# Gathering the rows before the layer norm's weights, seeding the residual on VectorE, and a fifth small expert, in a two-layer mixture-of-experts kernel

**Trace summary.** How to read it: one execution, slowest core, us unless ns; L and a number is a source line. 1 busy time by engine, 2 the same in 40 slices (tenths; PEclk the granted TensorE clock), 3 DMA queues, 4 the chain that set the end, 5 groups by cost and what they waited for, 6 DMA issues and landing times.

```text
span 843.4 us, 11341 instructions
## 1 busy us (share of the span) xinstructions
PE 798.5 (95%) x4571; PEld 467.2 (55%) x4571; DVE 278.4 (33%) x788; ACT 183.0 (22%) x453; POOL 59.1 (7%) x47
## 2 busy tenths in 40 slices
PE   4999999999999999999979999989899999999984
PEld 3888558864653444344448768654554434443542
DVE  0555775463531121121215113441651121111124
ACT  1333331431300110111112224642311101101112
POOL 1002220011100000000004100000210000000001
PEclk9999999999999999999999999989999999999997
DMA  9952252254879999999999640206979999999992
GB/s 304 385 212 101 99 200 96 105 234 168 347 281 391 409 388 360 426 418 424 418 392 382 224 181 2 99 26 250 423 294 397 389 408 352 425 414 426 422 408 105
DMA packets 53267, 248.47 MB, mean 295 GB/s; under 512 B 5080, under 2 KB 8032, under 8 KB 45024
## 3 DMA queue, kind: packets, MB, share of 16 engines
q1 hardware_dynamic: 47872, 241.18, 72.5%
q0 software_dynamic: 1456, 5.26, 1.8%
q10 hardware_dynamic: 3888, 1.31, 0.7%
HBM read 246.67 MB, written 1.06 MB: 294 GB/s over the span
## 4 chain that ended last, share of the span: by engine, by line
PE 83%; DVE 6%; DMA 6%; ACT 2%; issue 1%; ACTq 1%; POOL 0%; POOLq 0%; DVEq 0%
PE bank L966 18%; PE bank L641 17%; PE bank L1002 10%; PE bank L945 6%; DMA arena<-in_moe_w_down 6%; PE bank L1011 4%; PE bank L888 3%; PE bank L1271 3%; PE bank L613 2%; PE bank L870 2%; PE bank L960 2%; PE bank L1257 2%; PE bank L650 2%; PE bank L1223 1%; DVE arena L1797 1%
## 5 line engine op out<-in xcount | busy, mean ns | idle before, releaser
L1322 ACT ACTIVATE arena<-bank 128x512 f32<-128x512 f32 (+7 forms) x158 | 72.4, 463 | 491.1 <-PE bank L966 145.9
L966 PE MATMUL bank<-arena 128*64 128x512 f32 x704 | 155.3, 594 | 0.0
L641 PE MATMUL bank<-xT,arena 128*128 128x256 f32 x640 | 145.7, 386 | 1.1 <-DVE xT L1694 1.0
L641 PEld LDWEIGHTS bank<-xT,arena 128*128 128x128 f32 x640 | 122.3, 193 | 19.9 <-issue 3.2
L966 PEld LDWEIGHTS bank<-arena 128*64 128x64 f32 x704 | 49.7, 137 | 95.6 <-issue 95.3
L1002 PE MATMUL bank<-arena 128*64 128x512 f32 x340 | 78.6, 596 | 0.0
L2097 DVE COPY arena<-bank 64x512 f32<-64x512 f32 x24 | 16.7, 694 | 134.4 <-PE bank L1002 134.4
L945 PEld LDWEIGHTS bank<-arena,xN 128*128 128x128 f32 x448 | 53.0, 192 | 6.6 <-issue 4.8
L945 PE MATMUL bank<-arena,xN 128*128 128x128 f32 x448 | 54.4, 275 | 1.4 <-ACT arena L1322 1.4
L2323 POOL TENSOR_TENSOR xN<-xN,arena 128x512 f32<-128x512 f32 x14 | 24.9, 1790 | 413.4 <-DVE xN L1904 413.4
L1002 PEld LDWEIGHTS bank<-arena 128*64 128x64 f32 x340 | 23.4, 137 | 42.3 <-issue 40.8
(11 more groups left out here) (232 smaller groups left out, 782.7 us busy)
## 6 DMA issues: line engine op xcount, KB each, us to landing
arena<-in_moe_w_gate SPq DMA_DIRECT2D x32, 2048.0 KB, 11.6
arena<-in_moe_w_up SPq DMA_DIRECT2D x32, 2048.0 KB, 15.1
arena<-in_moe_w_down SPq DMA_DIRECT2D x26, 2048.0 KB, 15.0
arena<-in_a_w_in SPq DMA_DIRECT2D x7, 2048.0 KB, 20.6
arena<-in_b_w_kv SPq DMA_DIRECT2D x4, 2048.0 KB, 20.2
arena<-in_moe_w_down SPq DMA_DIRECT2D x6, 1024.0 KB, 20.5
arena<-in_a_w_out SPq DMA_DIRECT2D x2, 2048.0 KB, 8.0
arena<-in_b_w_q SPq DMA_DIRECT2D x2, 2048.0 KB, 23.7
```

The source lines that it names most:

```text
L641: last = pe.matmul(ps(name, i)[:, 0:T], slot(n)[:, kc, ct * P:(ct + 1) * P], xT[:, kc, :], start=kc == 0, stop=kc == KC - 1)
L966: last = pe.matmul(GU[par][64 * half:64 * half + 64, :], xeT[:, kc, par * CAP:(par + 1) * CAP], w[:, :, kc, 256 * half:256 * half + 256], ...
L1322: return act.activation(out_, in_, f, **kw)
```

**Timings so far.**

| | before |
|---|---|
| measured, median of 3 (us) | 845.77 (842.7 to 850.9) |
| profiled execution (us) | 845.72 |
| its span (us) | 843.4 |
| TensorE busy, share of the span | 798.5 us, 95% |
| VectorE, ScalarE, GpSimd busy (us) | 278.4, 183.0, 59.1 |
| mean granted clock of TensorE | 0.983 |
| read from HBM | 246.67 MB, 294 GB/s over the span |
| experts of layer 0, of layer 1 (us from the start) | 227 to 444, 620 to 832 |
| one gate-and-up with 64 places (L966), in the chain | 6.87 us |
| one gate-and-up with 32 places (L1025), in the chain | 3.59 us |
| one down with 64 places (L1002), in the chain | 3.43 us |

**Task.**

```python
def layer_norm(x, w, b):
    xf = x.astype(F32)
    mu = xf.mean(-1, keepdims=True)
    var = jnp.square(xf - mu).mean(-1, keepdims=True)
    return ((xf - mu) * lax.rsqrt(var + LN_EPS) * w.astype(F32) + b.astype(F32)).astype(x.dtype)
...
def grouped_moe(x, router_w, router_b, w_gate, w_up, w_down):
    ...
    y = jnp.zeros_like(x)
    for e in range(N_EXPERTS):
        h = jax.nn.silu(x @ w_gate[e]) * (x @ w_up[e])
        y = y + gate[..., e:e + 1] * (h @ w_down[e])
    return y
...
    for l in range(DEPTH):
        ...
        x = layer_norm(DN_ALPHA * x + h, ln_w[l, 0], ln_b[l, 0])
        y = grouped_moe(x, router_w, router_b, moe_w_gate[l], moe_w_up[l], moe_w_down[l])
        x = layer_norm(DN_ALPHA * x + y, ln_w[l, 1], ln_b[l, 1])
```

**Modification.** The layer norms ahead of the experts write only the normalised rows to `xN`; weight and bias are no longer put on them. The gather takes these rows, and ScalarE (and VectorE for one half of the first pair) puts weight and bias on as the gathered columns leave PSUM, in four operations of 128x128 in place of one of 128x512. The residual is written into the banks Y by VectorE (`seed`, two operations for each half of a token tile), and the products with `alphaI`, the passes of `weigh` and those of GpSimd fall away there; `route` on TensorE has fillers in their place. The expert ahead of the last four gets 32 places and four column tiles as well. On ScalarE's queue, the two copies of the turned input now stand ahead of the loads of constants, which had been put behind the arrival of x.

```diff
@@ -576,7 +576,7 @@
                 spare_down(1, xTh)
-                sp.wait_ge(Sm["x_ready"], 8 * layer + 4)
+                sp.wait_ge(Sm["seeded"], 4 * layer + 4)
                 own_down_rest()
@@ -920,9 +919,7 @@
 
-                stay_warm(4, 7)
-                pe.wait_ge(Sm["x_ready"], 8 * layer + 2)
-                residual(f"y{layer}", range(2), alone=True)
+                stay_warm(8, 7)
                 pe.wait_ge(Sm["sel_ready"], layer + 1)
@@ -932,8 +929,7 @@
                 filled(pe.matmul(ps(rk)[:, 2 * NE:3 * NE], ones, sel[:, NE:2 * NE], start=False, stop=True), rk)
-                pe.wait_ge(Sm["x_ready"], 8 * layer + 3)
-                residual(f"y{layer}", (2,), alone=True)
+                stay_warm(6, 7)
 
@@ -949,13 +945,15 @@
                     if par == 0:
-                        pe.wait_ge(s["xe_ready"], e + 2)
+                        pe.wait_ge(s["xe_ready"], e + 1)
                     after_load(pe, (layer, "g", e))
...
                             for kc in range(KC):
+                                if kc == 4 and part == 0:
+                                    pe.wait_ge(s["xe_right"], 1)
                                 for half in range(2):
@@ -1015,14 +1013,15 @@
                     e, par = NE - 4 + j, j % 2
+                    at_ = j * LITE if j >= 0 else CAP
                     if j == 0:
-                        pe.wait_ge(s["xe_ready"], 2 * GROUPS)
+                        pe.wait_ge(s["xe_ready"], 2 * GROUPS - 1)
                     after_load(pe, (layer, "g", e))
...
                         for c in range(4):
-                            last = pe.matmul(GU[par][32 * c:32 * c + 32, 0:256], xeT[:, kc, j * LITE:(j + 1) * LITE],
+                            last = pe.matmul(GU[par][32 * c:32 * c + 32, 0:256], xeT[:, kc, at_:at_ + LITE],
                                              w[:, :, kc, P * c:P * c + P], start=kc == 0, stop=kc == KC - 1)
@@ -1031,8 +1030,8 @@
                     last = pe.transpose(GU[par][:, 0:P], hN[:, par, 0:P], ident)
-                    if j == 1:
-                        pe.wait_ge(s["G_built"], GROUPS)
+                    if par == 1 and j < 2:
+                        pe.wait_ge(s["G_built"], GROUPS if j == 1 else GROUPS - 1)
                         for tt in range(TT):
@@ -1040,7 +1039,7 @@
                     e, par = NE - 4 + j, j % 2
-                    to = (YD, XG)[par]
+                    to = (YD, XG)[par] if j >= 0 else YD
                     pe.wait_ge(s["ht_ready"], e + 1)
@@ -1109,31 +1108,36 @@
                     a = 2 * pair
-                    gate_up(a + 1, 1)
+                    if last:
+                        gate_up_lite(-1)
+                    else:
+                        gate_up(a + 1, 1)
                     turn_hidden(a, 0, pair)
...
                         scatter(pair - 1)
-                    pe.wait_ge(s["xe_ready"], a + 3)
+                    pe.wait_ge(s["xe_ready"], a + 2)
                     tokens(1)
                     down(a, 0)
-                    turn_hidden(a + 1, 1, pair)
                     if last:
+                        turn_lite(-1)
                         gate_up_lite(0)
                     else:
+                        turn_hidden(a + 1, 1, pair)
                         gate_up(a + 2, 0)
                     pe.wait_ge(s["ys_ready"], 4 * pair + 2)
-                    down(a + 1, 1)
-
-                stay_warm(2, 7)
+                    if last:
+                        down_lite(-1)
+                    else:
+                        down(a + 1, 1)
+
                 pe.wait_ge(s["P_built"], 1)
-                pe.wait_ge(Sm["x_ready"], 8 * layer + 4)
                 tokens(0)
                 tokens(1, to=YD)
-                residual(f"y{layer}", (3,), alone=True)
                 gate_up(0, 0)
                 wait_emptied(pe, f"rk{layer}")
+                pe.wait_ge(Sm["seeded"], 4 * layer + 4)
                 two_experts(0, first=True)
@@ -1327,7 +1331,10 @@
                 act.dma_start(dst, src.to_broadcast([P, HA])).then_inc(ld_gates, 16)
-            act.wait_ge(ld_x, 16)
+            for i in (0, 2):
+                wait_full(act, "xT0", i)
+                emptied(go(xT[:, 2 * i:2 * i + 2, :], ps("xT0", i).rearrange("p (a b) -> p a b", a=2), ACT.Copy), "xT0", i)
+
@@ -1336,10 +1343,6 @@
-
-            for i in (0, 2):
-                wait_full(act, "xT0", i)
-                emptied(go(xT[:, 2 * i:2 * i + 2, :], ps("xT0", i).rearrange("p (a b) -> p a b", a=2), ACT.Copy), "xT0", i)
 
@@ -1486,8 +1489,11 @@
                     act.wait_ge(s["gathered"], count)
-                    go(xeT[:, 4 * half:4 * half + 4, :], XG[:, :].rearrange("p (a b) -> p a b", a=4), ACT.Copy)\
-                        .then_inc(s["xe_ready"], 1)
+                    for j in range(4):
+                        kc = 4 * half + j
+                        last = go(xeT[:, kc, :], XG[:, j * P:(j + 1) * P], ACT.Identity,
+                                  scale=lnc[:, 0, 2 * layer, kc:kc + 1], bias=lnc[:, 1, 2 * layer, kc:kc + 1])
+                    last.then_inc(s["xe_ready"], 1)
 
@@ -1510,14 +1516,17 @@
                     act.wait_ge(s["down_done"], NE - 4 + j + 1)
+                    at_, src = (LITE * j, (YD, XG)[j % 2]) if j >= 0 else (CAP, YD)
                     for c in range(2):
-                        last = go(ys[LITE * j:LITE * j + LITE, 256 * c:256 * c + 256], (YD, XG)[j % 2][32 * c:32 * c + 32, 0:256],
-                                  ACT.Copy)
-                    last.then_inc(s["lite_left"], 1)
+                        last = go(ys[at_:at_ + LITE, 256 * c:256 * c + 256], src[32 * c:32 * c + 32, 0:256], ACT.Copy)
+                    last.then_inc(s["lite_left" if j >= 0 else "ys_ready"], 1)
 
...
                     a = 2 * pair
-                    silu_gate(a + 1, 1)
+                    if last:
+                        silu_lite(-1)
+                    else:
+                        silu_gate(a + 1, 1)
                     tokens(0, a + 3)
@@ -1525,7 +1534,10 @@
                         silu_gate(a + 2, 0)
-                    result(a + 1, 1)
+                    if last:
+                        result_lite(-1)
+                    else:
+                        result(a + 1, 1)
 
@@ -1895,6 +1910,16 @@
 
+            def seed(layer, tt, n, parts=(0, 1)):
+
+                name, i = f"y{layer}", 2 * tt + n
+                to, by = ps(name, i)[:, :], lnp[:, :, 512 * n:512 * n + 512]
+                if 0 in parts:
+                    before_fill(dve, name, i)
+                    step(dve.scalar_tensor_tensor(spread(to), mixed(tt, n), ALPHA, spread(by[:, 0, :]), ALU.mult, ALU.mult))
+                if 1 in parts:
+                    dve.scalar_tensor_tensor(to, by[:, 1, :], ALPHA, to, ALU.mult, ALU.add).then_inc(Sm["seeded"], 1)
+
@@ -1941,10 +1966,9 @@
                             dve.wait_ge(ld_lnp, 32 * (r + 1))
-                            wait_full(dve, f"xT{r + 1}", 0)
                             for n in range(2):
-                                weigh(y, 0, n)
-                    wait_full(dve, f"xT{r + 1}", 2)
+                                seed(r // 2, 0, n)
+                    seed(r // 2, 1, 0)
                     return
@@ -1998,7 +2022,7 @@
                 emptied(last, name)
-                weigh("yb" if layer else "ya", 1, 0)
+                seed(layer, 1, 1, (0,))
                 dve.wait_ge(Sm["exp_done"], layer + 1)
@@ -2020,7 +2044,6 @@
                 dve.tensor_tensor(t8(sel), t8(b_), bc(gr, GRP), ALU.mult).then_inc(Sm["sel_ready"], 1)
-                weigh("yb" if layer else "ya", 1, 1)
                 dve.wait_ge(Sm["sel_ready"], layer + 1)
@@ -2028,6 +2051,7 @@
 
+                seed(layer, 1, 1, (1,))
                 name = f"rk{layer}"
@@ -2050,7 +2074,7 @@
                 step(dve.tensor_reduce(rank, beats, AX_X, ALU.add))
-                dve.tensor_scalar(small_[:, FIXED:NE], rank, FREE - 4 + 0.5, float(CAP - LITE), ALU.is_gt, ALU.mult)
+                dve.tensor_scalar(small_[:, FIXED:NE], rank, FREE - 5 + 0.5, float(CAP - LITE), ALU.is_gt, ALU.mult)
                 step(dve.tensor_tensor(moved, rank.unsqueeze(1).to_broadcast(sq12), first12.unsqueeze(2).to_broadcast(sq12),
@@ -2112,17 +2136,17 @@
                     dve.wait_ge(s["ht_done"], NE - 4 + j + 1)
-                    if j == 1:
+                    if j in (-1, 1):
                         dve.tensor_copy(hTG[:, 1, 256:512], GU[1][:, 256:512])
...
                     dve.wait_ge(s["down_done"], NE - 4 + j + 1)
+                    at_, src = (LITE * j, (YD, XG)[j % 2]) if j >= 0 else (CAP, YD)
                     for c in (2, 3):
-                        last = dve.tensor_copy(ys[LITE * j:LITE * j + LITE, 256 * c:256 * c + 256],
-                                               (YD, XG)[j % 2][32 * c:32 * c + 32, 0:256])
-                    last.then_inc(s["lite_right"], 1)
```

(54 more changed lines are left out.)

**After the run.** Faster: a run takes 0.78% less time than it did.

The kernel after takes 839.62 us in the median of 11 runs (837.65 to 842.25); its ratio to the kernel before is 0.9922, with a 95% interval of 0.990 to 0.9945. On the 845.77 us of before that is 6.6 us less. In the runs taken beside it the kernel before took 848.1 us in the median of 11 (842.57 to 852.35), so the gain in microseconds depends on which runs of it are taken, and this text goes by the ratios, each of which is to runs of the kernel before taken beside it. Both kernels vary from run to run by more than 4 us.

A forecast was written before the change was run, and what follows sets the result against it. A chain of dependent steps bounds the kernel up to the first expert, then loads set the end. 4.8 + 2 x 2.0 + 2 x 0.3 = 9.4 us, less 1.2 for later waits, gives 8.2 us: 837.5 us, range 832.5 to 842.5.

The forecast's parts named there:

- the slightly likelier case of the forecast: Whole kernel: faster by over 1%, chance 0.49, against 0.46 for within 1% and 0.05 for slower.
- a lump of 1.2 us taken off for later waits: Whole kernel: 1.2 us of the summed 9.4 us would be swallowed by later waits, leaving 8.2 us.
- 4.8 us for it: Kernel start: with ScalarE's copies first, TensorE begins its projection near 11.3 us, not 16.15; about 4.8 us are kept.
- the 2.0 us for each layer's front: Ahead of each layer's first gate-and-up: residual removal, VectorE changes and an earlier gather, less the evacuation, gain 2 us a layer.
- the gather start 0.5 us sooner: Each layer's front: with seeding and without GpSimd's additions, the gather starts about 0.5 us sooner.
- the residual behind the gather: Each layer, between gather and first gate-and-up: this residual, 1.89 us, goes.
- four seeding operations: Each layer's front, on VectorE: two weighings of 1.99 us become four seeding operations, estimated at 3.5 us.
- the operations of VectorE that had stood beside GpSimd's additions: Each layer's front: with GpSimd's additions gone, operations that stalled beside it lose about 2 us.
- The evacuation in four operations: First pair of experts in each layer: evacuation in four pieces takes back about 0.5 us.
- The loads set each layer's end: Within the experts, loads set the end; DMA engines are full (share 1.01) in layer 0's last stretch, TensorE busy 19.50 of 25.00 us.
- The forecast of 0.3 us a layer: Fifth small expert: frees TensorE about 3.3 us in gate-and-up and 1.7 in down, but bytes are unchanged; 0.3 us a layer counted.
- The way to the slower side: If the fifth smallest free expert has over 32 tokens, the slow path reloads experts: about 1800 us; slower had chance 0.05.

The follow-up runs named there:

- the kernel with an unchanged start: Kernel after with the order of the first loads and the fifth expert put back, leaving unweighted gather, seeding and fillers; ratio 0.999 (0.9967 to 1.0013).

**Why the prediction was right, and which of its steps was not.**

The forecast was 837.5 us, 8.2 us below before; measured were 839.62 us and a ratio of 0.9922 (0.990 to 0.9945), that is 6.6 us. The time lies in the forecast range of 832.5 to 842.5 us and the direction was right; the slightly likelier case of the forecast, faster by over 1%, did not come. Part of the hit is luck: the forecast for the two layers' fronts was 3.2 us too high, and it was covered by a lump of 1.2 us taken off for later waits and by a range of 5 us to each side.

**The main cause is the order of ScalarE's first work.** With this part alone the kernel took 0.995 of the time before (0.9925 to 0.9974), 4.2 of the 6.6 us. In the kernel before, behind the arrival of x, ScalarE issued eight small loads, up to 13.5 us, one of which (the router's bias, spread over all partitions) held it for 2.93 us, then loaded its activation table for 1.28 us, and only then made its two copies of the turned input; TensorE's first projection started at 16.15 us. With the copies first the table is loaded at 4.58 us, while x is still under way, and the projection starts at 11.08 us: 5.07 us sooner, 4.75 without the 0.3 us by which x landed sooner. The prediction had 4.8 us for it and said that they are kept. They were: in the kernel with this part alone the first layer's output projection stood 5.8 us earlier, some 1 us of it by the run, as the kernel with an unchanged start had it 1.1 us earlier too.

**The step that failed is the 2.0 us for each layer's front**, the stretch between the last products of the mixer and the first gate-and-up. With the unweighted gather and the seeding alone the kernel took 0.999 of the time before (0.9967 to 1.0013), 0.8 us and not 4. In the kernel after, the front is 1.8 us shorter in layer 0 and 0.0 us in layer 1 (28.51 us, was 28.48), and the first pair of experts gave back 0.9 us in each. The prediction let the gather start 0.5 us sooner, counted from the same place; it started at the same time in layer 0 and 1.8 us later in layer 1.

Several pieces were as forecast: the residual behind the gather (1.89 us) is gone, four seeding operations take 3.46 us (forecast 3.5) where two weighings took 1.99 us, and the operations of VectorE that had stood beside GpSimd's additions are faster, 0.28 us for 1.63, 0.19 for 1.10 and 0.16 for 0.92, 3.0 us in all (forecast about 2). In the kernel before each of the three ended within 0.2 us of the addition beside it. By the Trainium skill, "SBUF — State Buffer", section "Who interferes with whom", VectorE and GpSimd contend for one pair of ports, held as a lock and not shared; the three durations agree with it. In layer 1, 0.7 us more of idle time, 1.6 us more for the logits and a gap ahead of the gather that is 0.7 us longer stand against 1.3 us less on VectorE from the logits to the gather's matrix, which makes the 1.8 us. What was missing in the sum is this:

- The clock of TensorE. In layer 1 the seeding of the first token tile stands on VectorE's way to the second tile, so TensorE is idle for 2.12 us ahead of that tile's turn, where it was 1.41 us. Behind it the router's logits in layer 1 took 3.60 us at a granted clock of 0.70 over the 8 us around them, where they took 1.96 us at 0.96, and in the one other kernel without the seeding 1.96 us too. In all five profiled kernels with the seeding and two fillers there they took 3.59 or 3.60 us in layer 1; with six fillers in place of two they took 1.96 us and the front was 2.6 us shorter. The two levels of the clock are 1.2 and 2.4 GHz. "TensorE: Matmul & The Clock Gate" of the Trainium skill, section "What's actually happening", says that the gate lets through half of the pulses unless TensorE has been busy of late; the runs of layer 1 agree. Layer 0 is another matter. There VectorE waits for the output projection behind the seeding (1.48 us, was 2.93), so the seeding opened no idle time: TensorE waits 0.27 us in both kernels. Still the logits took 2.92 us, 1.0 us more than before, and in kernels with the same instructions there 1.96 to 2.95 us, in one without any seeding 2.75. So layer 0's loss to the clock is a matter of the run and not of this change.
- The fillers ahead of the ranks. Eight fillers stand between the logits and the ranks of the tokens, in part at the lower clock. In layer 1 they took 6.4 us and ended 1.3 us behind the choice of experts, and VectorE waited 0.92 us for the ranks (0.57 us in layer 0), where it had not waited before. This took back part of what VectorE had gained by GpSimd's absence. With the clock kept up in layer 1 by the six fillers ahead of the turn, the wait is gone.
- The fillers between the ranks and the gather. The matrix for the gather was ready at 608.07 us and the gather began at 609.90 us, behind the last of six fillers, a gap of 1.83 us where it had been 1.09. These six took the place of two fillers and a piece of the residual and are as long, so the gather could not come sooner by a faster VectorE. With two fillers it began 0.12 us behind the matrix at the same speed, and the front was 1.9 us shorter in layer 1. The prediction noted the fillers and never asked what they would hold up.
- The evacuation in four operations cost 0.9 us in the first pair of each layer, forecast 0.5.

**The loads set each layer's end: held, within limits.** The fifth small expert frees TensorE of some 5 us a layer, and taking it out of the kernel after changed nothing that the runs can show (0.9911, 0.9881 to 0.9941, beside 0.9922). Its time turned into waiting: TensorE waited for loads for 14.1 us with it and for 7.1 us without, and from the first gate-and-up to the landing of the last load the two layers took 396.9 us with it and 397.2 us without. The forecast of 0.3 us a layer for it was small enough to do no harm; 0 is as good. But the loads are not alone. With 1.97 MB a layer less, 4.6 us at the rate of the trace, the kernel came down by 5.6 us and not by 9.3, and the DMA share fell from 1.02 to 0.96 in a stretch in which TensorE had no idle time. So an earlier start does reach the end, as the 4.2 us show, while relief of TensorE in the last pair does not. That it does because the freeing of the slots and TensorE's work both move with it is the reading that fits, not tested by itself.

**The way to the slower side**, an overflow of an expert with 32 places, did not come: no pass of the slow path is in the trace.

What stays open: the parts add to 4.2 + 0.8 us, with nothing for the fifth expert, and the whole is 6.6 us. The intervals of the three ratios reach about 2 us to each side, so there is no gap to explain and none is excluded. The time from the first gate-and-up to the last load's landing spreads from 196.6 to 200.2 us among kernels with the same bytes, which moves a single profiled span as much as any front did.

**What to carry to other kernels.**

When work is moved off TensorE onto an engine that feeds it, look at the idle time that this opens on TensorE: here 0.7 us more of it came with 1.6 us more for the products behind it, at the lower clock. Fillers belong into a wait that is there anyway, and only as many as it holds: four more ahead of the turn helped in layer 1, where TensorE had waited 2.12 us, and held the turn back by 1.2 us in layer 0, where it had waited 0.27. Six between the ranks and the gather held the gather for 1.8 us in each layer. Fillers that replace work hold the queue as long as that work did, and longer when the clock is down. And look for the engine that both issues loads and does the first step of the chain: putting two copies of 0.6 us ahead of its issues was the largest part of this change.

**What was not expected of the hardware.**

A gate-and-up of 32 places took 6.47 us (layer 0) and 6.06 us (layer 1) behind idle times of 4.02 and 5.19 us, and 3.66 us elsewhere; the granted clock was 0.55 and 0.59 during the two. So TensorE that ran ahead of its loads got its next product at the lower clock. These two were waited out, as the down weights landed later still. The last down product of layer 1, behind the last load, was not: behind 2.8 to 2.9 us of waiting it took 1.93 us in the four kernels without a fifth small expert and 3.2 to 3.6 us in the four with one. In layer 0 it was the other way in the kernel after, 1.93 us where the kernel before had 3.62, so a last product at the lower clock, 1.6 us, can fall to either layer.

The two seeding operations differ though both write 128x512 to PSUM: 1.03 us for the one that reads two operands from SBUF with the column order mixed, 0.70 us for the straight one with one operand in PSUM.
